# A two-layer transformer on eight cores: ten attention blocks instead of 18 beside the second layer's norm, later square sums, and value products at both ends of the window attention

### Which function is being tuned?

```python
D_MODEL = 1024; BATCH = 16; SEQ = 2048; DEPTH = 2
HEAD_DIM = 64; BLOCK = 128; WINDOW = 128; FFN_HIDDEN = 2816

def rms_norm(x, g):
    xf = x.astype(jnp.float32)
    y = xf * lax.rsqrt(jnp.mean(xf * xf, axis=-1, keepdims=True) + NORM_EPS)
    return (y * g.astype(jnp.float32)).astype(x.dtype)

def swiglu(h, w_gate_up, w_down):
    g, u = jnp.split(h @ w_gate_up, 2, axis=-1)
    return (jax.nn.silu(g) * u) @ w_down

def reference(...):
    for l in range(DEPTH):
        h = rms_norm(x, attn_norm[l])
        if l < N_A:      # layer 0: softmax(c=0) - lam * softmax(c=1), times v, causal
            x = x + diff_attention(h, ...)
        else:            # layer 1: keys and values from x, previous and own block
            kw, vw = shared_kv(x, ...)
            x = x + swa_sink_attention(h, ..., kw, vw)
        x = x + swiglu(rms_norm(x, ffn_norm[l]), w_gate_up[l], w_down[l])
```

### Which lines change?

Three edits of the order. The first acts in stage 4 alone: ten steps of layer 0's attention stand beside layer 1's projection and norm, and 22 beside its gate and up products (before, 18 and 14). The second acts in stages 1 to 8: the sum of a chunk's squares comes after both halves of the next output chunk instead of between them. The third acts in stages 1 to 7: of layer 0's last two value tiles only the last is still put at the start of layer 0's attention; the other returns to layer 1's attention, where one value item now stands after the first two items, and two before the last. No arithmetic is added or removed.

```diff
 def front_steps(s):
 
-    return {NMT - 1: 47}.get(s % NMT, 18) if all(layers(s)) else 0
+    return {0: 10, NMT - 1: 47}.get(s % NMT, 18) if all(layers(s)) else 0
...
 def late_values(s):
 
-    return [("vv", 1, v, hf) for v in (6, 7) for hf in range(2)] if all(layers(s)) else []
+    return [("vv", 1, v, hf) for v in (7,) for hf in range(2)] if all(layers(s)) else []
...
-    return out + weave(units, vals) + ([("halo",)] if l1 else [])
+    if not (l0 and l1):
+        return out + weave(units, vals) + ([("halo",)] if l1 else [])
+
+    return out + units[:2] + vals[:1] + weave(units[2:-1], vals[1:-2]) + vals[-2:] + units[-1:] + [("halo",)]
...
-            if k < 2:
-                att += late_values(s)[2 * k:2 * k + 2]
+            if k == 0:
+                att += late_values(s)
...
         for o in range(8):
-            dense.append(("wo1", o, 0))
+            dense += [("wo1", o, 0), ("wo1", o, 1)]
             if o > 0:
                 dense.append(("ss", 3, o - 1))
-            dense += [("wo1", o, 1), ("sq", 3, o)]
+            dense.append(("sq", 3, o))
```

### What does the profiler show before the change?

How to read it: one execution, slowest core, us unless ns; L and a number is a source line. 1 busy time by engine, 2 the same in 40 slices (tenths; PEclk the granted TensorE clock), 3 DMA queues, 4 the chain that set the end, 5 groups by cost and what they waited for, 6 DMA issues and landing times.

```text
span 3938.3 us, 64848 instructions; the slowest of 8 cores (3920.0 to 3938.3 us)
## 1 busy us (share of the span) xinstructions
PE 3595.2 (91%) x19960; PEld 1632.5 (41%) x19960; DVE 1744.1 (44%) x3493; ACT 1875.2 (48%) x3216; POOL 467.1 (12%) x501
## 2 busy tenths in 40 slices
PE   5598889998999989999889998999899998999979
PEld 1233334443444434444334443444444444444434
DVE  5554565344444434343554354533454444442242
ACT  5355654346634566434532464434664346652230
POOL 3001300031001300002201130002200021000000
PEclk9599999999999999999889999999999999999979
DMA  8399469441244311353226422353223541125314
GB/s 252 112 302 313 163 211 292 159 139 60 76 148 159 125 44 60 103 180 122 77 96 190 141 101 68 111 188 129 81 70 122 166 139 50 56 82 175 130 57 146
DMA packets 150952, 530.95 MB, mean 135 GB/s; under 512 B 15968, under 2 KB 16224, under 8 KB 144736
## 3 DMA queue, kind: packets, MB, share of 16 engines
q1 hardware_dynamic: 137040, 482.56, 37.5%
q0 software_dynamic: 13584, 44.25, 3.7%
HBM read 461.93 MB, written 65.01 MB: 134 GB/s over the span
## 4 chain that ended last, share of the span: by engine, by line
PE 72%; DVE 9%; issue 7%; ACT 6%; DMA 4%; POOL 1%; DVEq 0%; ACTq 0%; SPq 0%; POOLq 0%
PE ps L657 39%; PE ps L895 14%; PE ps L821 6%; PE ps L790 6%; PE ps L724 3%; ACT PT L1010 2%; PE ps L663 2%; DMA ring<-wscr 1%; PE ps L749 1%; ACT sqn L969 1%; POOL t L1383 1%; DMA out<-xb 1%; DMA xb<-x 1%; PE ps L709 1%; DVE PT L1209 1%
## 5 line engine op out<-in xcount | busy, mean ns | idle before, releaser
L657 PE MATMUL ps<-hA,ring 128*128 128x512 bf16 x3840 | 969.8, 386 | 41.6 <-DVE hA L1151 21.4
L1010 ACT ACTIVATE PT<-ps 128x512 bf16<-128x512 f32 (+1 forms) x1528 | 768.3, 542 | 492.5 <-PE ps L790 425.4
L895 PE MATMUL ps<-hid,ring 128*128 128x512 bf16 x2816 | 639.2, 380 | 0.6 <-DVE hid L1289 0.6
L657 PE MATMUL ps<-hC,ring 128*128 128x512 bf16 x2816 | 632.8, 381 | 3.1 <-DVE hC L1151 2.5
L657 PEld LDWEIGHTS ps<-hA,ring 128*128 128x128 bf16 x3840 | 343.9, 99 | 432.7 <-issue 121.5
L1277 DVE TENSOR_TENSOR xb<-xb,ps 128x512 f32<-128x512 f32 x256 | 175.7, 687 | 728.4 <-PE ps L895 365.8
L657 PE MATMUL ps<-hB,ring 128*128 128x512 bf16 x1664 | 417.9, 388 | 15.7 <-DVE hB L1148 11.5
L821 PE MATMUL ps<-V,PT 128*128 128x129 bf16 x4352 | 378.7, 228 | 45.6 <-DVE PT L1209 35.2
L657 PEld LDWEIGHTS ps<-hC,ring 128*128 128x128 bf16 x2816 | 273.9, 98 | 338.4 <-issue 16.2
L895 PEld LDWEIGHTS ps<-hid,ring 128*128 128x128 bf16 x2816 | 275.6, 98 | 332.8 <-issue 5.9
L821 PEld LDWEIGHTS ps<-V,PT 128*128 128x128 bf16 x4352 | 277.3, 101 | 195.2 <-issue 144.9
(11 more groups left out here) (116 smaller groups left out, 3114.5 us busy)
## 6 DMA issues: line engine op xcount, KB each, us to landing
ring<-wscr SPq DMA_DIRECT2D x644, 512.0 KB, 3.5
KT<-w SPq DMA_DIRECT2D x46, 1024.0 KB, 10.6
V<-w SPq DMA_DIRECT2D x46, 1024.0 KB, 10.5
wscr<-ring SPq DMA_DIRECT2D x92, 512.0 KB, 10.8
xb<-x POOLq DMA_DIRECT2D x64, 256.0 KB, 5.5
out<-xb POOLq DMA_DIRECT2D x64, 256.0 KB, 4.4
ob<-x POOLq DMA_DIRECT2D x32, 256.0 KB, 8.3
t<-pos POOLq DMA_DIRECT2D x8, 256.0 KB, 6.5
```

What stands on the lines that cost most here:

```text
L657: mm = pe.matmul(bank(b), lhsT=sv[:, kc, colo:colo + 128], rhs=act[:, kc, :], start=(kc == 0), stop=(kc == 7))
L895: mm = pe.matmul(bank((4 + o % 2, (7, 0)[o % 2])[l]), lhsT=slab_view(n, 128)[:, i, :], rhs=hid[:, kc, :], start=(kc == 0), stop=(kc == NHC ...
L1010: act.activation(out=PT[step % 3][:, 512 * half:512 * half + N], in_=bank(SBANK[step][half], 0, N), func=AF.Exp, scale=0.125).then_inc(a_p, 1)
```

### What were the times without the change?

| what | value |
|---|---|
| measured time, median of 3 runs (lowest to highest) | 4058.95 us (3945.47 to 4305.32) |
| profiled execution, its own time | 3939.84 us |
| profiled execution, span of the slowest core | 3938.3 us |
| TensorE matmul busy | 3595.2 us, 91% |
| ScalarE busy | 1875.2 us, 48% |
| VectorE busy | 1744.1 us, 44% |
| mean granted TensorE clock of the cores | 0.955 to 0.960 |
| chain of work that ended last | TensorE 72%, VectorE 9%, issue 7%, ScalarE 6%, DMA 4% |

### Did it help?

The kernel now needs 1.1% less time.

The changed kernel takes 3918.79 us, median of 10 runs, the kernel before 4049.54 us (10 runs). In some executions of either kernel, the profiled one of the changed kernel among them, the four cores of a die run at a lower clock and take longer, so the ratio is formed without such executions, not from the medians, and the changed kernel's trace is read from its undisturbed die, cores 0 to 3. The ratio is 0.9891, 95% interval 0.9838 to 0.9943. That is 1.1%, or about 43 us of the 3939.84 us that the profiled execution of before took (0.0109 x 3939.84). Rows are from core 3, as the rows of before are.

What follows compares the result with a forecast made beforehand. TensorE was taken to bound the kernel, its work unchanged. Terms of 5, 6 and 5 us sum to 16 us off the profiled 3939.84, giving 3924 us, range 3900 to 4060, its upper part for the spread of measured times.

Steps and rivals of the forecast that it cites:

- the ten steps: Stage 4, output projection to first gate products: of some 16 us idle, 6 go and 1 returns beside gate and up; 5 us gained.
- the later sums: Layer 1's norm: a half chunk more cover takes most of its waits for sums of squares; 6 us gained.
- the value products: Window attention's ends filled, about 1 us in each of seven stages; one value tile less starting layer 0's attention; 5 us gained.
- Within 2%: Whole kernel: the forecast outcome of a time within 2% of before, chance 0.94; faster or slower by over 2%, 0.03 each.
- A quarter of them are layer 1's: Waits for squares: of some 34 us left over four kinds of norm, a quarter is layer 1's; 6 us gained.
- The second step: Whole kernel: the change can fill or open TensorE's idle stretches and move its clock; the 16 us sum counts no clock gain.
- The fear that a thinner start of layer 0's attention would give it back: Start of layer 0's attention: one value tile less there opens 1 to 2 us in each of seven stages.
- the forecast's 51 us: Stage 4, output projection to first gate products: 51 us long, TensorE busy for 35.14, at a granted clock of 0.79.
- The way in which it could end slower: Ten steps too few to cover last residual to first gate product, plus thinner starts of layer 0's attention: 3952 us.

### Why the prediction had the right sign and too small a size

The forecast took 16 us off 3939.84, in three terms: 5 for the ten steps, 6 for the later sums, 5 for the value products. The change took off about 43 us (ratio 0.9891, 0.9838 to 0.9943), 2.7 times as much. "Within 2%" came true. That the measured 3918.79 us lies near the forecast 3924 is luck: the forecast started from one execution, while ten executions of the kernel before have a median of 4049.54, and it took off too little.

In what follows a stage is one round of the kernel, layer 0 of one tile of 512 tokens beside layer 1 of the tile before it; a chunk is 128 output features of layer 1's output projection, eight products in two halves of four, whose squares TensorE sums later by one more product.

**The main cause of the gain is that the sum of a chunk's squares comes half an output chunk later.** With this edit alone the kernel ran at 0.9931 (0.9905 to 0.9956), about 27 us faster; with it alone undone the changed kernel ran at 0.9966 (0.9954 to 0.9977) instead of 0.9891. This sum waits for a chain from the projected chunk through VectorE's residual add to ScalarE's square; beside layer 1's norm TensorE waited for it 26 us on core 3, and in the changed kernel 6 in the four stages that had most of it. In the last stage, where no attention stands between, each chunk took 2.95 us and takes 1.94.

**The step that failed most: "A quarter of them are layer 1's, and a half chunk more cover takes most of it: 6 us".** "Them" are the 34 us of waits for squares that were left without the longest wait and without stage 4's 8 us; the size was guessed by dividing them evenly over four kinds of norm. Read by stage on core 3, layer 1's norm had 5.3 us of such waits in stage 1, 8.1 in stage 4, 4.7 in stage 5, 7.5 in stage 8 and 0.6 in the rest: 26 us of the 42 that are left without the longest wait, and without stage 4 18 of the forecast's 34, over half and not a quarter. In place of 6 us the edit alone gave about 27; by stretches 28.0, of which 21.3 was idle time and 6.7 shorter products. The last stage was forgotten as a place of its own: it alone gave 7.1 us. A head of layer 0's attention has 4 key blocks in stage 4, 8 in stages 1 and 5 and 16 in stages 3 and 7, so that VectorE's work at the end of a head comes between the chunks most often in the first three; stages 3 and 7 had none of these waits. That this work sets which stages stall was read from the trace and not tested by itself.

**The second step: the sum had only idle time in it.** The forecast said that the change could move TensorE's clock, and gave that no microseconds. The same 19960 matmuls took 18.1 us less on core 3 (3595.2 to 3577.1), two fifths of the 45.3 us. On the four cores that can be compared it was 16.0 of 42.3 us. The mean granted clock of core 3 went from 0.956 to 0.961. This core's clock was at full (2.4 GHz) or half (1.2 GHz), so 0.956 means 8.8% of 3938 us at half, or 347 us, and 0.961 means 7.8% of 3893, or 304: by this estimate some 43 us less at half, which is up to 21 us of product time. One execution shows the direction from cause to effect: 54 products whose results were thrown away, put into stage 4's stalls in the kernel before, raised the clock ahead of the gate products from 0.82 to 0.89 and made that stretch and the gate and up stretch together 2.6 us shorter. Eight 128x512 products behind a wait of 3.62 us took 3.06 us, and 1.89 us elsewhere in the same trace. By the Trainium skill, "TensorE: Matmul & The Clock Gate", Part 1: The HAM clock gate, the engine's default state is the throttled one and activity releases it. This trace agrees: the slow eight products stand right behind the wait.

**Value products at both ends of the window attention: the reason was right, the term too small.** I forecast 5 us; this edit alone ran at 0.9961 (0.9936 to 0.9987), and by stretches it took off 13.3 us. Idle time in the window attention fell by 1.6 us per stage, where 1 us was forecast: 11.1 us in seven stages. The fear that a thinner start of layer 0's attention would give it back came true in part: 5.1 us of idle time opened ahead of the gate products. The other 7.3 us are shorter products, to which the forecast gave nothing. In the changed kernel the waits of full score products on exponentials rose from 25.6 to 35.8 us, and with this edit alone to 42.3. Moving one value tile back without placing products at the ends gained nothing (16.2 us more in the window attention, 15.8 less in the stretch behind it).

**Ten steps instead of 18: 5 us forecast, 3.7 measured** in stage 4 with this edit alone (ratio 0.9990, 0.9976 to 1.0003, so not told from none by time alone). The reason given, that VectorE's work for a head delays the residual adds, is real in the trace of before (it works on a head from 1946.06 us on and adds the chunk at 1950.43, whose sum waited 4.45 us), but taking two heads away did not take the waits for squares away (8.1 us before, 7.5 with this edit alone). Idle time, mean of eight cores, fell by 3.9 us ahead of the gate products and rose by 2.9 beside them, where 6 and 1 were forecast; the rest of the gain was product time, at a clock of 0.90 ahead of the gate products where it was 0.82. One reading was off as well: the forecast's 51 us "from output projection to first gate products" end 5 us behind the first gate product, which started at 1989.93 us; the stretch itself lasted 46 us, 14 of them idle.

**The way in which it could end slower occurred in part, and was outweighed.** With ten steps, the wait of the first gate product for the normed input grew from 2.9 to 5.0 us in stage 4. The thinner starts of layer 0's attention opened 1.9 to 2.8 us of idle time each in stages 1, 2 and 6 with the value edit alone, and 0.5 us or none in the others.

### What carries over to other kernels?

Count a recurring wait stage by stage, and do not divide it evenly. Look first at a last stage that has no other work to interleave: here each of its chunks paid 0.86 us, and one reordering took that away in all of them. Try a dependent product a whole independent block behind its producer where half a block leaves a stall, as it did here. Where a stretch of stalls runs at a reduced TensorE clock, price the products around the stalls too: here they made two fifths of the gain.

### What did the runs show that was not expected?

The clock can fall in a stretch whose waits are all short. The window attention of stage 4 in the kernel before ran at a mean granted clock of 0.77 in 33 us, with 26.92 us busy and no single wait of TensorE over 1.0 us. In stage 3, right behind the window attention, eight value products with no wait before them took 3.11 us in the kernel before, where the granted clock was 0.72 over 6 us, and 1.90 us with the value edit alone, where it was 1.00 over 7 us (timeline of TensorE, core 3: the kernel before, then the value edit alone):

```profile
1409.98 3.11 PE L724 MATMUL ps<-ring,hA 128*128 128x512 bf16 x8
```

```profile
1421.05 1.90 PE L727 MATMUL ps<-ring,hA 128*128 128x512 bf16 x8
```

But moving such products changes the length of a stretch little by itself: with one value tile per stage moved back alone, seven window attentions grew by 16.2 us, four more than the 12.2 us that the 56 products of seven value tiles take at full clock (0.217 us each, by 131 products in 28.44 us in the last stage). What decides between the two levels at a given spot was not tested; the same stretch of the same kernel differs between cores, 0.94 on core 0 and 0.77 on core 3 for stage 4's window attention before.
